# Hybrid decoder trunk: the short convolution computed by GpSimd, and the key squares' low half formed ahead of the attention split

## What was changed

The convolution moves to GpSimd: a product, a scaling with the bias, twice a scaling and a sum, and the product with `a_b`. VectorE signals `conv_x` when its three bands are there, and waits for `conv_read` before it overwrites S2. ScalarE rounds `ya` later than before, and VectorE forms its low half later. In the pairs but the last, the low half of the key squares (`square_lo`) comes ahead of the attention split (`attention_lo`); in the first pair of a layer the layer norm of the last block, its rounding and its low half come later.

```diff
+            def convolution(pairs, j):
+                tap = lambda k: par[:, R_CW + 4 * k + j:R_CW + 4 * k + j + 1]
+                pool.wait_ge(conv_x, pairs + 1)
+                nc.gpsimd.tensor_tensor(conv_in[:, 2:2 + T], S1[:, :], S2[:, :], ALU.mult).then_inc(conv_read, 1)
+                pool.drain()
+                nc.gpsimd.tensor_scalar(S1[:, :], conv_in[:, 2:2 + T], tap(2), par[:, R_CB + j:R_CB + j + 1],
+                                        ALU.mult, ALU.add)
+                pool.drain()
+                for k in (1, 0):
+                    nc.gpsimd.tensor_scalar(conv_part[:, :], conv_in[:, k:k + T], tap(k), None, ALU.mult)
+                    pool.drain()
+                    nc.gpsimd.tensor_tensor(S1[:, :], S1[:, :], conv_part[:, :], ALU.add)
+                    pool.drain()
+                nc.gpsimd.tensor_tensor(S1[:, :], S1[:, :], S0[:, :], ALU.mult).then_inc(ya_pre, 1)
+                pool.drain()
...
 # GpSimd, in each layer, ahead of add_squares
+                pool.wait_ge(par_in, l * 16 + 16)
+                for j in range(PAIRS):
+                    convolution(l * PAIRS + j, j)
...
 # ScalarE, last pair
-                        ya_round()
                         fold_round(heads + 1)
                         gelu_u()
+                        ya_round()
                         split_hi(at, 8)
 # ScalarE, other pairs
                     rms_chain(nch, misc, HD, misc_free)
-                    if j == 0:
-                        ln_round(l, 3)
                     split_hi(at, 6)
...
                     act.wait_ge(qk_nrm, heads + 4)
+                    if j == 0:
+                        ln_round(l, 3)
                     yc_half(m0 + M_E0)
...
                     gelu_u()
-                    ya_round()
                     split_hi(at, 10)
                     yb_round()
                     ln_exp_table()
+                    ya_round()
...
 # VectorE
                     def convolution():
                         dve.drain()
-                        tt(conv_in[:, 2:2 + T], S1[:, :], S2[:, :], ALU.mult)
...
-                        tt(S1[:, :], S1[:, :], S0[:, :], ALU.mult).then_inc(ya_pre, 1)
+                        dve.sem_inc(conv_x, 1)
 # VectorE, last pair
                         scaled(at, 3, S2[:, :])
+                        convolution()
                         split_lo(at, 6)
                         causal(h3 + 3)
-                        convolution()
...
+                        dve.wait_ge(conv_read, pairs + 1)
                         scaled(at, 4, S2[:, :])
...
-                        ya_rest()
                         fold_lo(heads + 1)
                         mixed(m0 + M_LAST_MIX, j1)
                         with_u(pairs)
+                        ya_rest()
                         split_lo(at, 8)
+                        dve.drain()
                         yb_rest()
 # VectorE, other pairs
                     split_lo(at, 5)
-                    if j == 0:
-                        layer_norm(3)
+                    square_lo(l * 8 + (j * 2 + 3))
                     attention_lo(h3)
-                    square_lo(l * 8 + (j * 2 + 3))
                     if j == 0:
                         layer_norm_lo(2)
                     nch = l * CHAINS + (j * 2 + 3)
                     head_norm(nch, QT, par[:, R_GQ:R_GQ + 1])
-                    if j == 0:
-                        layer_norm_lo(3)
                     scaled(at, 3, S0[:, :])
                     split_lo(at, 6)
                     causal(h3 + 3)
+                    if j == 0:
+                        layer_norm(3)
                     head_norm(nch + 1, KT, par[:, R_GK:R_GK + 1])
                     softplus_sum(h3 + 3)
                     yc_add(heads, 0)
+                    if j == 0:
+                        layer_norm_lo(3)
                     fold_sums(heads + 1)
...
+                    convolution()
                     k_rest(heads + 4)
-                    convolution()
                     mixed(m0 + M_MIX, j1)
                     split_lo(at, 9)
+                    dve.wait_ge(conv_read, pairs + 1)
                     scaled(at, 6, S2[:, :])
...
                     with_u(pairs)
-                    ya_rest()
                     scaled(at, 7, flat(gates))
                     split_lo(at, 10)
                     causal(h3 + 6)
                     yb_rest()
                     scaled(pl["A"](j + 1), 0, gates[:, KC + j + 1, :])
+                    ya_rest()
                     softplus_sum(h3 + 6)
```

More of the change, by code:

```diff
@@ L196, in build @@
         conv_in = sb("conv_in", [P, 2 + T])
+        conv_part = sb("conv_part", [P, T])
         N2 = conv_in[:, 2:2 + T]
@@ L289, in build @@
         yc_ok = sem("yc_ok")
+        conv_x = sem("conv_x")
+        conv_read = sem("conv_read")
         ya_pre = sem("ya_pre")
@@ L1436, in flat @@
                         return t[:, j1, :].rearrange("p a t -> p (a t)")
-                    def tap(k):
-                        return par[:, bass.ds(j + (R_CW + 4 * k), 1)]
                     def convolution():
                         dve.drain()
-                        tt(conv_in[:, 2:2 + T], S1[:, :], S2[:, :], ALU.mult)
[L1445 to L1451, removed]
-                        tt(S1[:, :], S1[:, :], S0[:, :], ALU.mult).then_inc(ya_pre, 1)
+                        dve.sem_inc(conv_x, 1)
                     def ya_rest():
```

## The program it belongs to

```python
h = rmsnorm(x); P = h @ w_in[l]                       # columns: a_b a_c a_x s_u s_v q k v gates
ya = a_b * conv3(a_c * a_x)                           # short causal convolution, 3 taps and a bias
yb = gelu(s_u) * (tril(w_s) @ layernorm(gelu(s_v)) + b_s)      # in chunks of 128 tokens
q, k = rmsnorm(q), rmsnorm(k)                         # per head of 64
log_1m = where(mask, log_sigmoid(-z), 0)              # z = q k^T / 8, strictly causal
yc = where(mask, exp(log_sigmoid(z) + suffix_sum(log_1m)), 0) @ v
merged = sum_i sigmoid(gate_i) * (branch_i @ w_branch_out[i])
x = x + merged @ w_o[l]
x = x + swiglu(rmsnorm(x))
```

## Where the time went without the edit

| | |
|---|---|
| time, median of 3 (lowest, highest) | 1646.74 us (1646.6, 1647.34) |
| profiled execution: time, span | 1646.1 us, 1644.4 us |
| PE (matmul) busy | 1636.7 us, 100% of the span |
| PEld (weight load) busy | 1360.2 us, 83% |
| DVE (VectorE) busy | 969.1 us, 59% |
| ACT (ScalarE) busy | 783.5 us, 48% |
| POOL (GpSimd) busy | 50.8 us, 3% |
| granted TensorE clock | 1.0 of full speed |

### Its profile

How to read it: one execution, slowest core, us unless ns; L and a number is a source line. 1 busy time by engine, 2 the same in 40 slices (tenths; PEclk the granted TensorE clock), 3 DMA queues, 4 the chain that set the end, 5 groups by cost and what they waited for, 6 DMA issues and landing times.

```text
span 1644.4 us, 20945 instructions
## 1 busy us (share of the span) xinstructions
PE 1636.7 (100%) x7394; PEld 1360.2 (83%) x7394; DVE 969.1 (59%) x1302; ACT 783.5 (48%) x1113; POOL 50.8 (3%) x49
## 2 busy tenths in 40 slices
PE   9999999999999999999999999999999999999999
PEld 8888888888888888888888888888888888888887
DVE  6898887554554434434648888875455544344344
ACT  7788886333343223223457888763334432232231
POOL 1000000000120000000120000000001100000000
PEclk9999999999999999999999999999999999999999
DMA  5222222223323223232332222223233232323223
GB/s 195 97 68 78 78 89 72 96 89 102 102 91 101 96 96 101 90 103 89 125 119 90 77 77 77 78 77 98 94 102 102 90 102 90 102 92 99 97 95 128
DMA packets 46860, 158.15 MB, mean 96 GB/s; under 512 B 5456, under 2 KB 5712, under 8 KB 46800
## 3 DMA queue, kind: packets, MB, share of 16 engines
q1 hardware_dynamic: 46656, 157.34, 29.2%
q10 hardware_dynamic: 144, 0.03, 0.0%
HBM read 155.26 MB, written 2.10 MB: 96 GB/s over the span
## 4 chain that ended last, share of the span: by engine, by line
PE 94%; DVE 4%; ACT 1%; DVEq 1%; issue 0%; ACTq 0%
PE bank L461 28%; PE bank L462 28%; PE bank L465 28%; PE z L489 2%; PE z L563 1%; PE bank L489 1%; PE z L462 1%; PE z L465 1%; PE z L461 1%; PE misc L586 1%; PE misc L583 1%; DVE w_lo L1179 1%; PE z L552 1%; PE z L551 1%; DVE S L1348 0%; DVE v_all L1409 0%
## 5 line engine op out<-in xcount | busy, mean ns | idle before, releaser
L461 PE MATMUL bank<-xg_hi,w_hi 128*128 128x512 f32 x1472 | 574.4, 390 | 0.0
L462 PE MATMUL bank<-xg_lo,w_hi 128*128 128x512 f32 x1472 | 573.4, 390 | 0.0
L789 ACT ACTIVATE w_hi<-raw 128x1024 fp32r<-128x1024 f32 (+1 forms) x294 | 302.3, 1034 | 472.2 <-DMA raw<-in_w_units 471.8
L1179 DVE TENSOR_TENSOR w_lo<-raw,w_hi 128x1024 fp32r<-128x1024 f32 (+1 forms) x294 | 357.2, 1219 | 38.7 <-ACT w_hi L789 21.5
L465 PE MATMUL bank<-xg_hi,w_lo 128*128 128x512 f32 x1472 | 364.1, 389 | 0.0
L462 PEld LDWEIGHTS bank<-xg_lo,w_hi 128*128 128x128 f32 x1472 | 276.5, 188 | 56.9
L465 PEld LDWEIGHTS bank<-xg_hi,w_lo 128*128 128x128 f32 x1472 | 276.2, 188 | 57.2
L461 PEld LDWEIGHTS bank<-xg_hi,w_hi 128*128 128x128 f32 x1472 | 276.3, 188 | 56.8
L1184 DVE TENSOR_TENSOR S<-bank,rstd 128x512 f32<-128x512 f32 x152 | 105.0, 691 | 256.1 <-PE bank L465 254.5
L461 PE MATMUL bank<-mid_hi,w_hi 128*128 128x512 f32 x474 | 184.6, 389 | 0.0
L462 PE MATMUL bank<-mid_lo,w_hi 128*128 128x512 f32 x474 | 184.4, 389 | 0.0
(11 more groups left out here) (204 smaller groups left out, 1708.7 us busy)
## 6 DMA issues: line engine op xcount, KB each, us to landing
raw<-in_w_units SPq DMA_DIRECT2D x278, 512.0 KB, 3.3
raw<-in_w_units SPq DMA_DIRECT2D x20, 256.0 KB, 2.6
xT<-in_x SPq DMA_DIRECT2D x8, 256.0 KB, 6.4
out_x<-xT SPq DMA_DIRECT2D x7, 256.0 KB, 4.1
ln_g<-in_sgu_ln_g SPq DMA_DIRECT2D x2, 256.0 KB, 4.9
ln_b<-in_sgu_ln_b SPq DMA_DIRECT2D x2, 256.0 KB, 5.4
sgu_bias<-in_sgu_b SPq DMA_DIRECT2D x2, 256.0 KB, 5.8
sw_raw<-in_sgu_w SPq DMA_DIRECT2D x2, 256.0 KB, 6.0
```

What stands on the lines that cost most here:

```text
L461: mm(dst[:, :], wh[:, k0 + k, :], his[k], start=(k % per == 0), stop=False)
L462: mm(dst[:, :], wh[:, k0 + k, :], los[k], start=False, stop=False)
L789: af(w_hi[at.slot(c)][:, 0:kc, :], raw[at.slot(c)][:, 0:kc, :], ACT.Copy).then_inc(hi_done, 1)
L1179: tt(w[:, 0:kc, :], r[:, 0:kc, :], h[:, 0:kc, :].bitcast(F32), ALU.subtract).then_inc(lo_done, 1)
```

## Forecast, written ahead of the run

TensorE was taken as the bound, busy 1636.7 us of a 1644.4 us span. Key squares (3.0 us) and perhaps 0.3 us from weight loads, counted as 3.2, gave 1646.7 - 3.2 = 1643.5 us, range 1642.2 to 1646.9 us.

## On the chip

Run time stayed within half a per cent, up by 0.35%.

| | before | after |
|---|---|---|
| time, median of 7 runs | 1647.09 us | 1652.47 us (1652.16 to 1653.37) |
| ratio, 95% interval | | 1.0035 (1.0025 to 1.0045) |
| profiled execution: time, span | 1646.1, 1644.4 us | 1652.41, 1650.7 us |
| DVE busy, instructions | 969.1 us, 1302 | 968.4 us, 1262 |
| POOL busy | 50.8 us | 142.5 us |

A forecast was written before the change was run, and what follows sets the result against it.

The forecast's parts named there:

- Both layers together give back 3.0 us: Key squares, first pair of each layer: low half ahead of the layer norm removes two TensorE waits of 1.5 us.
- is about 11 us: Convolution on GpSimd: four elementwise products or sums and three scalings, at 1.56 us each, about 11 us.
- Its result is wanted by ScalarE some 12 us after the start, and ScalarE has spare time behind that.: Rounding of GpSimd's convolution result: ScalarE waits 13.4 us in ten places for the mask, so nothing was counted.
- taking them away buys only slack: Convolution's five VectorE instructions a pair: TensorE waits for none, so removing them was counted as no gain.
- a way to a slower kernel: Rounding ahead of softplus: scalings twice as long make suffix sums about 1 us late in six pairs; about 1650 us; slower 0.13.

## Looking back

### Why the prediction was wrong

The forecast was 1643.5 us, won from a wait of 3.0 us at the key squares (TensorE's sum of squares over the key heads), with the convolution on GpSimd counted as free. The kernel took 1652.47 us. Two steps failed: the convolution was not free, and the wait removed was not won.

**The main cause.** ScalarE works in the order of its program, and there the rounding of `ya` stands in front of the softplus; so the softplus, the first step towards the suffix sums, waits for GpSimd's convolution. In the six pairs in which this happens GpSimd takes 12.4 to 13.3 us for it. In the first pair ScalarE was ready for the rounding 10.7 us after GpSimd began, stood for 2.07 us, and started the softplus 1.86 us later than before. TensorE, which had 0.46 us to spare at the suffix sums, waited there 6.6 us in all, in four places. With the rounding put behind the softplus, GpSimd computing as before, the kernel took 1646.69 us, 5.8 us less; the softplus was then only 0.47 us later than before, held by the mask alone. With memsets in GpSimd's place that lasted 11.5 us the kernel took 1645.51 us, and with two memsets more (13.1 us in the first pair) 1652.50 us, though VectorE ran undisturbed in both.

**Step by step.**

- "Both layers together give back 3.0 us" (the key squares). The wait did vanish, and the matmuls behind it came 1.7 us earlier in each layer. But with this part alone, the convolution left on VectorE, the kernel took 1647.16 us against 1646.72: TensorE waited 3.1 us at the suffix sums instead. The step took every microsecond of a wait removed as won, without asking whether the next operand that TensorE needs would be there earlier too. It came from a chain over VectorE and ScalarE that had 0.46 us to spare, and the new order made that chain later: VectorE stood idle for 1.39 us at the key squares, until ScalarE had rounded them, and did the layer norm afterwards instead of in that time. The softplus came 1.09 us later than before. In the changed kernel this also made GpSimd begin 0.73 us later than with the old order.
- The convolution on GpSimd "is about 11 us". This term was about right for a GpSimd left alone and mis-sized for this place. Busy time was 11.5 us a pair (91.6 us for eight), and with the gaps between its instructions it came to between 12.8 and 13.3 us in the first three pairs of layer one; in the last, with less of VectorE beside it, to 11.3 us (10.4 busy). The scalings that wrote to `conv_part` took 1.93 us on average, the last product 1.96 us, against the 1.56 us assumed for all; such a scaling took 1.56 us where no VectorE instruction ran beside it.
- "Its result is wanted by ScalarE some 12 us after the start, and ScalarE has spare time behind that." It wanted it after 10.7 us, because it was placed ahead of the softplus. The spare time that was counted, 13.4 us of waiting for the mask in ten places, was 0.67 us in each of the six pairs concerned. With the rounding out of the way the wait for the mask ended at 123.8 us, while GpSimd ended at 124.64 us. The two terms, each off by one or two microseconds, decide the sign.
- The five instructions less on VectorE: "taking them away buys only slack". It bought not even that. VectorE lost 40 instructions of 27.5 us in sum, and its busy time went from 969.1 to 968.4 us, because others took up to twice their time beside GpSimd. With GpSimd only writing, it was 943.9 us. Once the rounding is out of the way this is worth 3.3 us: 1646.69 us with GpSimd reading, 1643.41 us with it writing only.
- The forecast did name a way to a slower kernel: ScalarE blocked at the rounding, the suffix sums late by about 1 us in six pairs. This mechanism is what happened, though TensorE waited in four places, by 0.9 to 2.3 us, and not in six. It was given about one chance in eight and tied to scalings of twice the length; some 2 us more for the whole chain were enough. A lower clock of TensorE added 1.6 us in layer two, which nothing in the forecast allowed for.

The Trainium skill, page "SBUF — State Buffer", section "Who interferes with whom", says that a VectorE instruction with two SBUF inputs contends with a GpSimd instruction that reads SBUF, and not with one that only writes it. The trace agrees: the low half of a unit went from 1.22 to 2.33 us beside the convolution and was 1.22 us beside memsets, and an addition with one input in PSUM stayed at 0.69 us. The delay can fall on the other side too: another low half kept 1.21 us while the scaling beside it took 2.48 us. The Trainium skill, page "Perfetto Trace Analysis", section "Optimizing Scalar/DVE Operations", warns that moving work between these two engines might not help; here VectorE's busy time fell by 0.7 us for 27.5 us moved.

**The forecast's number does exist**: with the rounding behind the softplus and GpSimd doing 11.5 us of memsets, the kernel took 1643.41 us. So the gain at the key squares can be had, but it needs VectorE's and ScalarE's chain to the suffix sums to be earlier as well. That kernel leaves the convolution out; how to have both is not shown.

**What stays open.** In the changed kernel the suffix sums are late again in the second and third pair of layer one, by 1.3 and 0.9 us, though TensorE has already been set back by the first. GpSimd began its convolutions at 111.88, 166.62 and 222.00 us, 54.7 and 55.4 us apart, while TensorE's pair lasted 54.1 us before. This fits a loop of late sums, late bands and a late convolution; no run isolates it. Why the lower clock followed the wait in layer two and not the one in layer one is open as well.

### What to carry to other kernels

When an engine is saturated, a wait removed from it is won only if the next thing it waits for comes earlier too: look up how much that next wait had to spare before booking the gain. A slow helper engine costs nothing only while its result is consumed behind the work that matters, so put the consumer in an in-order engine's program after the critical steps, not in front of them. Work moved from VectorE to GpSimd should be priced with both engines slowed, from a stretch in which both are busy with SBUF inputs.

### What the runs showed of the hardware

- VectorE and GpSimd slow each other instruction by instruction, and now one pays, now the other: a VectorE subtraction of 128x1024 that began 0.04 us after a GpSimd sum took 2.33 instead of 1.22 us, while one that began 0.18 us before a GpSimd scaling of 128x512 kept 1.21 us and the scaling took 2.48 instead of 1.56 us. A GpSimd memset of 128x512 (0.53 us) left VectorE alone.
- After a wait of 2.27 us in layer two TensorE's granted clock was at the 1.2 GHz level for about 3.4 us, which cost 1.6 us; after a wait of 2.25 us in layer one it stayed at 2.4 GHz. In the kernel with 20 memsets in the convolution's place the same happened after a wait of 2.24 us in layer two, and not after one of 2.59 us in layer one: the length of the wait alone did not decide. Kernels whose waits at that place stayed at about 1.5 us or below kept a mean granted clock of 1.000.
- The time hung on GpSimd's length very steeply: 1.3 to 1.6 us more in each pair (two memsets of some 0.6 us with their gaps) cost 7.0 us, 1.6 of it by the clock.
